# Two transformer blocks on eight cores: all splits of the third projection on VectorE, and the first block's masks loaded in units 4 to 13

## Chip, cores and metric

One Trainium2 chip, 8 cores, one program for all. The metric is device time in microseconds (us) of the slowest core, as a median over runs.

## The reference

`reference` runs two different transformer blocks, one after the other, on 256 tokens of width 2048 in fp32. Cut to what matters here:

```python
def first_block(x, ...):
    h = rms_norm(x, attn_norm)
    p = h @ w_in                                  # 2048 -> 5632, "w_in"
    a_u, a_v, b_b, b_c, b_x, q, k, v = split(p)
    y_a = spatial_gating(a_u, a_v, sgu_w, sgu_b)  # tril(sgu_w) mixes tokens, + sgu_b
    y_b = short_gated_conv(b_b, b_c, b_x, conv_w)
    y_c = dilated_mixture(q, k, v, q_norm, k_norm)  # normed heads, masked scores
    x = x + concat(y_a, y_b, y_c) @ w_out
    return x + square(relu(rms_norm(x, mlp_norm) @ w_mlp_in)) @ w_mlp_out

def second_block(x, ...):
    p = rmsnorm(x, norm1) @ w_in_2                # 2048 -> 5376, "w_in2"
    z, q, k, v = split(p)
    y = concat(rwkv7_bidir(z, ...), axial_gqa(q, k, v, ...))
    x = x + y @ w_out_2
    x = x + peer_ffn(rmsnorm(x, norm2), ...)      # top-k experts, gathered rows
    return rmsnorm(x, normf)
```

`rwkv7_bidir` starts with a token shift (each channel gets a share of the token before and after), makes decays and rates with small matmuls, and normalises its keys `kk` per head.

## The kernel before

Every core computes all of the projections; weights stream from HBM in blocks of 128x1024 fp32 words (512 KB). The projections form five stages, listed in `STAGES`: w_in (44 units of 2 blocks), w_out, mlp_in, mlp_out and w_in2 (42 units of 2 blocks). Blocks are numbered through; w_in2 begins at block 376. Below, blocks and units of w_in2 are counted from its own start.

A block passes through four engines. SyncE (SP) loads it into the ring `wring` of 4 slots (line 412) once the split of the block four places earlier is done. ScalarE casts it to bf16, the high part (`split_block`, line 437), after waiting for the load and for TensorE to have used the block four earlier. VectorE subtracts, which gives the low part (`split_block`, line 772; a tensor_tensor with both inputs in SBUF). TensorE multiplies with three bf16 matmuls for each of the block's eight 128x128 tiles (lines 1395 to 1397), so 24 matmuls a block: high by high, high by low, low by high. The first `RAW` = 6 blocks are not split; TensorE takes them in fp32 (line 1393).

Each engine's program is an order written out by hand. `for_units` gives the order on ScalarE and VectorE: for unit u first `split` of blocks 2u + 4 and 2u + 5, then `take_out(u)`, and a stage's other work hangs in `take_out` by unit number. TensorE's `product` starts unit u when unit u - 2 was taken (`freed`), waits for each block's low part (`lo_part`), and calls `after(u)` behind the unit.

In w_in2, `take_z` (VectorE) scales the product out of PSUM (line 1082), then calls `shift_z` (lines 957 and 960, two scalar_tensor_tensor that read SBUF twice) for the unit before, and more by number: `keys`, `summed_keys` (16, 17), `key_norm_root` (18; line 1036), `key_norm_factor` (20; a Newton step and line 1041, which sets `hr_ready`), `key_norm` (22; line 1046), `decayed_keys` (23; lines 1067, 1068), `rates_times_keys` (24; lines 1062, 1063), line 1125 (25), `swap_chunks` (26; lines 995 to 998). ScalarE's `scale_z` scales a copy (line 550), which `shift_z` waits for, and makes the root of the key norm at unit 18 behind a table load (line 561). TensorE's `between(21)` waits for `hr_ready` and spreads the key norms over the partitions with 8 fp32 matmuls of 8 rows, each in two passes (line 1516); line 1436 is the same for the query and key norms of the first block, after unit 16 of w_in. Units 20 to 27 of w_in2 are 129 tokens wide, not 256.

Who makes the low part is set by a list: for the 14 blocks of `POOL_BLOCKS` (of blocks 40 to 59, two of each three, from 40 on: 40, 41, 43, 44, 46, 47, 49, 50, 52, 53, 55, 56, 58, 59) GpSimd does it (line 716), with the semaphore `lo_pool`; `split_mine` leaves them out on VectorE. They are split in units 18 to 27. GpSimd waits only for the high part. Behind them on GpSimd stand two products (line 720) and the masks of the recurrence.

At the start ScalarE issues four loads right after the root of the first norm (lines 469 to 472): the score mask `dmask` (768 KB), `sgu_w` (512 KB), `sgu_b` (256 KB) and `cst_sel` (272 KB, selectors for head sums). Their readers: GpSimd multiplies `sgu_w` with its triangle (line 696; used after unit 36), TensorE waits for `cst_sel` after unit 12 (line 1427), VectorE for `dmask` from unit 22 on (line 865), and `sgu_b` is read in unit 37.

After w_in2 come the recurrence in five groups, the output projection and experts' query with weights from `w_tail`, and 64 gathers of expert rows.

Of the kernel before, what the change touches and what calls it, by code (L numbers as in the profile page):

```python
# [52 lines left out]
RING = 4  # L53
# [7 lines left out]
UNIT0, BLOCK0 = {}, {}  # L61
# [4 lines left out]
    _u += _n  # L66
    _b += _n * _per

POOL_BLOCKS = [BLOCK0["w_in2"] + 40 + k for k in range(20) if k % 3 < 2]
UNITS = {n: u for n, u, _ in STAGES}  # L70
PER = {n: p for n, _, p in STAGES}
BLOCKS = _b
# [1 line left out]
RAW = 6  # L74
# [4 lines left out]
LATE = 30  # L79
# [23 lines left out]
def build(nc, A):  # L103
    V, S_, PE, G_ = nc.vector, nc.scalar, nc.tensor, nc.gpsimd
    with ExitStack() as ctx:
        def sb(name, words):
            return ctx.enter_context(nc.sbuf_tensor(name, [P, words], F32))

        def sem(name):
            return ctx.enter_context(nc.semaphore(name))  # L110
# [8 lines left out]
        aux = sb("aux", 2816)  # L119
# [7 lines left out]
        wv = wring[:, :].rearrange("p (s k n) -> p s k n", s=RING, k=HALF)  # L127
        sv = sring[:, :].bitcast(BF16).rearrange("p (s v k n) -> p s v k n", s=RING, v=2, k=HALF)
# [9 lines left out]
        def words(base, n, inner=None, buf=arena):  # L138
            v = buf[:, base:base + n]
            return v if inner is None else v.rearrange("p (c t) -> p c t", t=inner)  # L140
# [13 lines left out]
        dmask = words(21504, 6 * T, T)  # L154
# [123 lines left out]
        const_in, mask_in, sguw_in = sem("const_in"), sem("mask_in"), sem("sguw_in")  # L278
        hi_done, lo_done = sem("hi_done"), sem("lo_done")
# [40 lines left out]
        fms_ready = sem("fin_mean")  # L320
        normf_in = sem("normf_in")
        restart_in, swap_done = sem("restart_in"), sem("chunks_swapped")
        lo_pool, h32_ready, xo_ready, r_swapped = sem("lo_done_pool"), sem("h32_ready"), sem("own_x"), sem("r_swapped")
        own_in = sem("own_picked")
        dl_used, sq_added = sem("state_sums_used"), sem("norm_squares_added")
        q_done = sem("decayed_r_ready")
        acc0, sq_chunk, acc_done = sem("norm_sum_zeroed"), sem("norm_squares"), sem("norm_sum")
# [23 lines left out]
        def hi_count(n):  # L351
            return n - RAW + 1


        def lo_part(n):
            if n in POOL_BLOCKS:
                return lo_pool, POOL_BLOCKS.index(n) + 1
            return lo_done, n - RAW + 1 - sum(k < n for k in POOL_BLOCKS)


        def tile_in(p):
# [8 lines left out]
        def for_units(name, split, take_out, first=0, stop=None, take_first=()):  # L370
            b0, n, per = BLOCK0[name], UNITS[name], PER[name]
            for u in range(first, stop or n):
                if u in take_first:
                    take_out(u, u % 2)
                for j in range(per):
                    k = b0 + per * u + j + RING
                    if RAW <= k < BLOCKS:
                        split(k)
                if u not in take_first:
                    take_out(u, u % 2)  # L380
# [50 lines left out]
        def _(act):  # L431
# [34 lines left out]
            norm_root(0)  # L466
            act.wait_ge(const_in, 32)
            S_.preload_act_table(ACT.Copy)
            act.dma_start(words(21504, 1536), A["dmask"]).then_inc(mask_in, 16)
            act.dma_start(words(23040, 1024), A["sgu_w"]).then_inc(sguw_in, 16)  # L470
            act.dma_start(words(24064, 512), A["sgu_b"]).then_inc(mask_in, 16)
            act.dma_start(words(2048, 544, buf=aux), A["cst_sel"]).then_inc(mask_in, 16)


            def first_mixing(u, r):
                if u == 11:
                    act.wait_ge(freed, 12)
                    S_.activation(qk_sq, pT[:, 0:12], ACT.Square).then_inc(sq_heads, 1)
                if u == 14:
                    act.wait_ge(hm_ready, 1)  # L480
                    S_.activation(hsr, hsm, ACT.Abs_reciprocal_sqrt).then_inc(hrt_ready, 1)
                    S_.preload_act_table(ACT.Exp)
                if u == 20:
                    for tt in range(2):
                        act.wait_ge(tr_ready, tt + 1)
                        S_.activation(vtok_c[:, tt, 0:512], ps[:, 4 + 2 * tt, :], ACT.Copy).then_inc(tr_freed, 1)
                        S_.activation(vtok_c[:, tt, 512:768], ps[:, 5 + 2 * tt, 0:256], ACT.Copy).then_inc(tr_freed, 1)
                if u in EXP_AT:
                    group = EXP_AT.index(u)
                    act.wait_ge(negm_ready, group + 1)  # L490
                    for n in range(4 * group, 4 * group + 4):
                        c = n % 2 * 12 + n // 2
                        S_.activation(PR[:, n], PR[:, n], ACT.Exp, bias=a_negm[:, c:c + 1],
                                      accum_out=a_den[:, c:c + 1]).then_inc(exp_ready, 1)
                if u == 31:
                    act.wait_ge(exp_ready, 24)
                    S_.activation(a_ln, a_den, ACT.Ln).then_inc(ln_ready, 1)
                if u == 32:
                    act.wait_ge(lse_ready, 1)
                    S_.activation(a_e, a_e, ACT.Exp).then_inc(alpha_ready, 1)  # L500
                    S_.preload_act_table(ACT.Copy)
                if u == 35:
                    for tt in range(2):
                        act.wait_ge(tr_ready, tt + 3)
                        S_.activation(vtok_a[:, tt], ps[:, 6 + tt, :], ACT.Copy).then_inc(tr_freed, 1)
                if 35 <= u < 41:
                    for hd in (2 * (u - 35), 2 * (u - 35) + 1):
                        act.wait_ge(pt_ready, hd + 1)
                        if hd >= 2:
                            act.wait_ge(pv_ready, hd - 1)  # L510
                        S_.activation(PTs[:, hd % 2], ps[:, 2 + hd % 2, :], ACT.Copy).then_inc(pt_copied, 1)
                if u == UNITS["w_in"] - 1:
                    split_y(0, 3, 1, 2)
# [101 lines left out]
            for g in range(5):  # L615
# [11 lines left out]
                for l in range(5):  # L627
# [7 lines left out]
                    u = late_unit(g, l)  # L635
# [56 lines left out]
        def _(pool):  # L692
# [18 lines left out]
                        G_.tensor_tensor(n_acc, n_acc, n_sq[:, r], ALU.add).then_inc(acc_done, 1)  # L711
            squares(1, "w_out")
            squares(2, "mlp_out")
            for n in POOL_BLOCKS:
                pool.wait_ge(hi_done, hi_count(n))
                G_.tensor_tensor(sv[:, n % RING, 1], wv[:, n % RING], sv[:, n % RING, 0], ALU.subtract).then_inc(lo_pool, 1)
            pool.wait_ge(e_ready, 3)
            pool.wait_ge(r_swapped, 1)
            for n in OWN_SLOTS:
# [40 lines left out]
        def _(v):  # L760
# [9 lines left out]
            def split_block(n):  # L770
                v.wait_ge(hi_done, hi_count(n))
                V.tensor_tensor(sv[:, n % RING, 1], wv[:, n % RING], sv[:, n % RING, 0], ALU.subtract).then_inc(lo_done, 1)  # L772
# [70 lines left out]
            def first_mixing(u, r):  # L843
# [18 lines left out]
                        V.scalar_tensor_tensor(pT[:, 2 * j:2 * j + 2], pT[:, 2 * j:2 * j + 2], col("q_norm" if j < 3 else "k_norm"),  # L862
                                               ps[:, 2 + j, :].rearrange("p (c t) -> p c t", t=T), ALU.mult, ALU.mult).then_inc(bc_used, 1)
                if 22 <= u < 30:
                    v.wait_ge(mask_in, 48)
                    for m in range(3 * (u - 22), 3 * (u - 22) + 3):
                        q, odd = m // 2, m % 2
                        hd, qt = 2 * (q // 2) + odd, q % 2
                        c, w = qt * 12 + hd, T
                        v.wait_ge(sc_ready, m + 1)  # L870
                        V.tensor_tensor_reduce(out=PR[:, 2 * hd + qt, 0:w], in0=ps[:, 2 + m % 6, 0:w], in1=dmask[:, 2 * (hd // 4) + qt, 0:w],
                                               scale=HD ** -0.5, scalar=LOWEST, op0=ALU.add, op1=ALU.max, accum_out=a_mx[:, c:c + 1]).then_inc(sc_used, 1)
                        if m % 4 == 3:
                            v.wait_ge(sc_used, m + 1)
                            h = hd - 1
                            V.tensor_scalar(a_negm.rearrange("p (q h) -> p q h", q=2)[:, :, h:h + 2], a_mx.rearrange("p (q h) -> p q h", q=2)[:, :, h:h + 2],
                                            -1.0, None, ALU.mult).then_inc(negm_ready, 1)
# [16 lines left out]
                if 33 <= u < 39:  # L894
                    for hd in (2 * (u - 33), 2 * (u - 33) + 1):
                        for qt in range(2):
                            n, c = 2 * hd + qt, qt * 12 + hd
# [235 lines left out]
                    V.scalar_tensor_tensor(pT2[:, R0:R0 + 8, third], pT2[:, R0:R0 + 8, third], unswapped, tb, ALU.mult, ALU.add).then_inc(r_swapped, 1)  # L1133
                    v.wait_ge(r_swapped, 1)

            def split_mine(n):
                if n not in POOL_BLOCKS:
                    split_block(n)
            for_units("w_in2", split_mine, take_z, 0, LATE)
            v.wait_ge(r_swapped, 1)  # L1140
            v.wait_ge(mask2_in, 16)

# [48 lines left out]
            for g, slot in enumerate(ORDER):  # L1191
# [16 lines left out]
                for l in range(5):  # L1208
# [4 lines left out]
                    u = late_unit(g, l)  # L1213
# [142 lines left out]
        def _(pe):  # L1356
# [66 lines left out]
            def first_mixing(u):  # L1423
                if u == RAW // 2 - 1:
                    pe.wait_ge(h_ready, KD)
                if u == 12:
                    pe.wait_ge(mask_in, 48)
                    pe.wait_ge(sq_heads, 1)
                    for c in range(12):
                        g = c // 4  # L1430
                        ins = mm(ps[0:8, 2 + g // 2, (g % 2) * T:(g % 2 + 1) * T], sel8[:, c % 4], qk_sq[:, c], start=c % 4 == 0, stop=c % 4 == 3)
                    ins.then_inc(hs_ready, 1)
# [175 lines left out]
            for g, slot in enumerate(ORDER):  # L1608
# [44 lines left out]
                for l in range(5):  # L1653
# [8 lines left out]
                    u = late_unit(g, l)  # L1662
# [302 lines left out]
```

## Time and profile before

| | us |
|---|---|
| median of 3 runs | 1785.9 |
| lowest, highest | 1782.65, 1947.06 |
| the profiled execution, its time | 1788.89 |
| its span, slowest core (core 5) | 1787.1 |
| spans of the 8 cores | 1768.6 to 1787.1 |
| busy: TensorE, weight loads | 1519.9, 1270.8 |
| busy: VectorE, ScalarE, GpSimd | 972.3, 706.4, 217.0 |

Engines: PE is TensorE (PEld its weight loads), DVE VectorE, ACT ScalarE, POOL GpSimd, SP SyncE; a q behind a name (SPq, ACTq) is the engine's instruction queue, where DMAs are issued. L957 is line 957 of the kernel. A row of an engine's time begins with start and length in us. In groups, `x7 | 7.4, 1054 | 0.0` is: seven instructions, 7.4 us busy, 1054 ns each in the mean, no idle time before them. Brackets give the idle time before an instruction and what ended it. Granted clock (PEclk) 1.00 is 2.4 GHz, 0.50 is 1.2 GHz.

### The profile page before, as it was taken

Reading aid. Unit: us, or ns where it says so; the run is one execution under the profiler, and the core shown is the slowest. Engines: PE = TensorE matmul, PEld = TensorE weight load, DVE = VectorE, ACT = ScalarE, POOL = GpSimd, SP = SyncE. Lnnn points to the kernel's source line nnn. Section 1 sums busy time; section 2 is a strip of 40 time slices with the busy share of each in tenths; the row PEclk is TensorE's granted clock in tenths of the full one; section 3 lists DMA queues with packets and bytes.
Section 4 is the critical chain, followed back from the end, with each engine's and each line's share of the span. In section 5 each row is a group of like instructions: output and inputs, shape, how many; then the busy total and the mean of one; then the engine's idle time right before and its main releaser. Section 6 shows DMA issues by size and latency. Waiting matters only on the chain.

```text
span 1787.1 us, 35597 instructions; the slowest of 8 cores (1768.6 to 1787.1 us)
## 1 busy us (share of the span) xinstructions
PE 1519.9 (85%) x15706; PEld 1270.8 (71%) x15706; DVE 972.3 (54%) x1352; ACT 706.4 (40%) x997; POOL 217.0 (12%) x190
## 2 busy tenths in 40 slices
PE   6999998999999999999999998997798888532233
PEld 5878876888888888788888887976688785110000
DVE  5546666666656565454444446687855552254433
ACT  4434634455555555444444444664444342110000
POOL 0000000220000000000000000004623220032331
PEclk9989999999999999999999999897899999655555
DMA  8745543666666666566666667344533316989997
GB/s 244 224 129 178 177 142 118 205 201 199 201 201 202 205 200 201 182 201 200 202 201 201 201 201 250 118 150 138 162 120 120 107 47 223 347 280 338 338 341 269
DMA packets 85034, 355.74 MB, mean 199 GB/s; under 512 B 9232, under 2 KB 11664, under 8 KB 72336
## 3 DMA queue, kind: packets, MB, share of 16 engines
q1 hardware_dynamic: 71856, 277.42, 50.0%
q0 software_dynamic: 9216, 67.11, 11.0%
q10 hardware_dynamic: 3808, 8.93, 1.7%
q8 instruction: 124, 2.03, 0.5%
q14 instruction: 30, 0.25, 0.0%
HBM read 353.16 MB, written 0.26 MB: 198 GB/s over the span
## 4 chain that ended last, share of the span: by engine, by line
PE 69%; DMA 14%; DVE 10%; ACT 3%; issue 3%; SPq 0%; POOL 0%; ACTq 0%; POOLq 0%; DVEq 0%
PE ps L1395 19%; PE ps L1396 19%; PE ps L1397 19%; DMA arena<-in_u_tab,arena 5%; PE ps L1644 4%; DMA arena<-in_v_tab,arena 4%; DMA hbuf<-in_w_tail 3%; DVE sring L772 2%; DMA wring<-in_w_in 2%; ACT sring L437 1%; DVE arena L1336 1%; PE ps L1574 1%; PE ps L1502 1%; PE ps L1794 1%; PE ps L1393 1%
## 5 line engine op out<-in xcount | busy, mean ns | idle before, releaser
L772 DVE TENSOR_TENSOR sring<-wring,sring 128x1024 bf16<-128x1024 f32 x440 | 538.9, 1232 | 532.9 <-ACT sring L437 532.1
L1395 PE MATMUL ps<-hbuf,sring 128*128 128x256 bf16 (+1 forms) x2352 | 624.3, 270 | 25.9 <-DVE aux L1082 22.7
L437 ACT ACTIVATE sring<-wring 128x1024 bf16<-128x1024 f32 x454 | 473.3, 1052 | 398.8 <-PE ps L1397 375.3
L1396 PE MATMUL ps<-hbuf,sring 128*128 128x256 bf16 (+1 forms) x2352 | 624.0, 270 | 0.0
L1397 PE MATMUL ps<-hbuf,sring 128*128 128x256 bf16 (+1 forms) x2352 | 623.6, 270 | 0.0
L1395 PE MATMUL ps<-arena,sring 128*128 128x256 bf16 x1280 | 349.6, 273 | 8.5 <-DVE arena L796 4.5
L1396 PE MATMUL ps<-arena,sring 128*128 128x256 bf16 x1280 | 349.6, 273 | 0.0
L1397 PE MATMUL ps<-arena,sring 128*128 128x256 bf16 x1280 | 349.5, 273 | 0.0
L1395 PEld LDWEIGHTS ps<-hbuf,sring 128*128 128x128 bf16 x2352 | 234.5, 100 | 60.7 <-DVE aux L1082 26.0
L1397 PEld LDWEIGHTS ps<-hbuf,sring 128*128 128x128 bf16 x2352 | 234.5, 100 | 24.5
L1396 PEld LDWEIGHTS ps<-hbuf,sring 128*128 128x128 bf16 x2352 | 234.3, 100 | 24.2
L1794 PE MATMUL ps<-arena 128*32 128x512 f32 x256 | 59.7, 1034 | 139.6 <-DMA arena<-in_v_tab,arena 78.8
L1794 PEld LDWEIGHTS ps<-arena 128*32 128x32 f32 x256 | 7.0, 142 | 192.1 <-DVE arena L1340 130.3
L1395 PEld LDWEIGHTS ps<-arena,sring 128*128 128x128 bf16 x1280 | 125.5, 98 | 23.9 <-DVE arena L933 4.3
L1397 PEld LDWEIGHTS ps<-arena,sring 128*128 128x128 bf16 x1280 | 125.5, 98 | 14.7
L1396 PEld LDWEIGHTS ps<-arena,sring 128*128 128x128 bf16 x1280 | 125.5, 98 | 14.7
L1336 DVE CUSTOM_DVE_ANT_0 arena<-arena 128x2048 f32<-128x2048 f32 x32 | 73.4, 2294 | 99.6 <-DMA arena<-in_u_tab,arena 99.1
L1644 PE MATMUL ps<-arena 64*64 64x64 f32 x2400 | 83.1, 227 | 21.1 <-DVE arena L1207 11.6
L1644 PEld LDWEIGHTS ps<-arena 64*64 64x64 f32 x2400 | 78.4, 142 | 28.8 <-issue 15.7
L702 POOL MEMSET aux<- 128x256 f32 x2 | 0.6, 312 | 605.9 <-DVE aux L942 334.1
L680 ACT ACTIVATE arena<-arena 128x4 f32<-128x4 f32 x8 | 1.6, 205 | 176.6 <-DVE arena L1336 176.6
L707 POOL TENSOR_TENSOR aux<-xT 128x256 f32<-128x256 f32 x32 | 24.8, 776 | 382.7 <-DVE xT L802 382.7
(364 smaller groups left out, 1241.8 us busy)
## 6 DMA issues: line engine op xcount, KB each, us to landing
wring<-in_w_in SPq DMA_DIRECT2D x172, 512.0 KB, 4.2
wring<-in_mlp_in SPq DMA_DIRECT2D x128, 512.0 KB, 4.2
wring<-in_mlp_out SPq DMA_DIRECT2D x128, 512.0 KB, 3.8
wring<-in_w_out SPq DMA_DIRECT2D x32, 512.0 KB, 4.2
wring<-in_w_tail SPq DMA_DIRECT2D x10, 1024.0 KB, 13.6
hbuf<-in_w_tail SPq DMA_DIRECT2D x10, 1024.0 KB, 16.9
sring<-in_w_tail SPq DMA_DIRECT2D x8, 1024.0 KB, 17.1
xT<-in_w_tail SPq DMA_DIRECT2D x4, 1024.0 KB, 15.0
```

The source lines that it names most:

```text
L437: S_.activation(sv[:, n % RING, 0], wv[:, n % RING], ACT.Copy).then_inc(hi_done, 1)
L707: G_.tensor_tensor(n_sq[:, r], x3[:, 2 * i + r], x3[:, 2 * i + r], ALU.mult).then_inc(sq_chunk, 1)
L772: V.tensor_tensor(sv[:, n % RING, 1], wv[:, n % RING], sv[:, n % RING, 0], ALU.subtract).then_inc(lo_done, 1)
L1336: V.tensor_tensor_reduce(out=junk, in0=rows[:, e % GATHERS], in1=hb, scale=1.0, scalar=0.0, op0=ALU.mult, op1=ALU.add, accum_out=dots[:, j ...
L1393: ins = mm(out, wv[:, b % RING, k], h32[:, kt], start=first, stop=last)
L1395: mm(out, sv[:, b % RING, 0, k], hi(kt)[:, at], start=first, stop=False)
L1396: mm(out, sv[:, b % RING, 0, k], lo(kt)[:, at], start=False, stop=False)
L1397: ins = mm(out, sv[:, b % RING, 1, k], hi(kt)[:, at], start=False, stop=last)
L1502: ins = mm(ps[:, 2 + i % 6, at:at + t1 - t0], lora[:, n, w, c * P:(c + 1) * P], pT2[:, unit, t0:t1], start=True, stop=True)
L1574: ins = mm(ps[TO * q:TO * q + TO, bank, 0:tile.shape[-1]], lhs, tile[:, q], start=first, stop=last)
L1644: ins = mm(out[b:b + HD, (c % 4) * HD:(c % 4 + 1) * HD], lhs[b:b + HD], rhs[b:b + HD], start=True, stop=True)
L1794: ins = mm(ps[TO * q:TO * q + TO, 0, :], gelu_spread[:, j], rows[:, e % GATHERS, 512 * q:512 * q + 512], start=j == 0, stop=j == SLOTS - 1)
```

## The change

`POOL_BLOCKS`, `lo_pool` and GpSimd's loop over them go; VectorE splits every block, in the order of blocks. The four loads move from before the first unit into ScalarE's `first_mixing`, one each in units 4, 6, 9 and 13, behind that unit's two casts; `cst_sel` gets a semaphore of its own, `sel_in`.

```diff
-POOL_BLOCKS = [BLOCK0["w_in2"] + 40 + k for k in range(20) if k % 3 < 2]
...
+        sel_in = sem("sel_in")
...
         def lo_part(n):
-            if n in POOL_BLOCKS:
-                return lo_pool, POOL_BLOCKS.index(n) + 1
-            return lo_done, n - RAW + 1 - sum(k < n for k in POOL_BLOCKS)
+            return lo_done, n - RAW + 1
...
             S_.preload_act_table(ACT.Copy)
-            act.dma_start(words(21504, 1536), A["dmask"]).then_inc(mask_in, 16)
-            act.dma_start(words(23040, 1024), A["sgu_w"]).then_inc(sguw_in, 16)
-            act.dma_start(words(24064, 512), A["sgu_b"]).then_inc(mask_in, 16)
-            act.dma_start(words(2048, 544, buf=aux), A["cst_sel"]).then_inc(mask_in, 16)
...
             def first_mixing(u, r):
+                if u == 4:
+                    act.dma_start(words(2048, 544, buf=aux), A["cst_sel"]).then_inc(sel_in, 16)
+                if u == 6:
+                    act.dma_start(words(23040, 1024), A["sgu_w"]).then_inc(sguw_in, 16)
+                if u == 9:
+                    act.dma_start(words(24064, 512), A["sgu_b"]).then_inc(mask_in, 16)
+                if u == 13:
+                    act.dma_start(words(21504, 1536), A["dmask"]).then_inc(mask_in, 16)
...
-            for n in POOL_BLOCKS:
-                pool.wait_ge(hi_done, hi_count(n))
-                G_.tensor_tensor(sv[:, n % RING, 1], wv[:, n % RING], sv[:, n % RING, 0], ALU.subtract).then_inc(lo_pool, 1)
...
-                    v.wait_ge(mask_in, 48)
+                    v.wait_ge(mask_in, 32)
...
-            def split_mine(n):
-                if n not in POOL_BLOCKS:
-                    split_block(n)
-            for_units("w_in2", split_mine, take_z, 0, LATE)
+            for_units("w_in2", split_block, take_z, 0, LATE)
...
                 if u == 12:
-                    pe.wait_ge(mask_in, 48)
+                    pe.wait_ge(sel_in, 16)
```

## Rows read from the trace of the kernel before

**Rows 1.** The page: its first line, and the DMA issues of the first stage
```profile
span 1787.1 us, 35597 instructions; the slowest of 8 cores (1768.6 to 1787.1 us)
...
wring<-in_w_in SPq DMA_DIRECT2D x172, 512.0 KB, 4.2
...
arena<-in_dmask ACTq DMA_DIRECT2D x1, 768.0 KB, 7.2
```

**Rows 2.** The start: waits, issue of block 7, its cast, windows (PE, PEld, DVE, ACT, POOL busy)
```profile
PE ps L1395 <- DVE sring L772: 2.8, 2, 2.2
...
27.42 0.33 SPq L412 DMA_DIRECT2D wring<-in_w_in  x1
...
36.84 1.06 ACT L437 ACTIVATE sring<-wring 128x1024 bf16<-128x1024 f32 x1 [7.83 <-DMA wring<-in_w_in]
...
36.99:39.21 2.22, 0.00 (x1) 0.00 (x1) 1.28 (x2) 0.91 (x1) 0.00 (x0) 1.00 0.89 304
39.21:45.00 5.79, 5.20 (x47) 4.45 (x48) 3.98 (x5) 4.23 (x4) 0.00 (x0) 1.00 0.65 212
```

**Rows 3.** Windows and chain of waits, 1204.9 to 1276.5 us (units 18 to 27 of w_in2)
```profile
1204.90:1276.50 71.60, 52.28 (x516) 46.52 (x513) 58.49 (x58) 30.76 (x36) 35.56 (x14) 0.79 0.50 155
...
by line: issue 19.2%; PE ps L1516 10.0%; DVE arena L957 10.0%; DVE arena L960 7.5%; DVE sring L772 5.2%; ACT sring L437 4.5%; DVE arena L1125 3.9%; PE ps L1395 3.8%; DVE aux L1082 3.7%; DVE arena L998 3.7%; PE ps L1397 3.6%; PE ps L1396 3.6
```

**Rows 4.** VectorE's instructions by line and shape, 1209.5 to 1277 us
```profile
L772 DVE TENSOR_TENSOR sring<-wring,sring 128x1024 bf16<-128x1024 f32 x6 | 8.6, 1440 | 12.4 <-ACT sring L437 12.3
L957 DVE SCALAR_TENSOR_TENSOR arena<-aux,par,arena 128x128 f32<-128x128 f32 x7 | 7.4, 1054 | 0.0
L960 DVE SCALAR_TENSOR_TENSOR arena<-aux,par,arena 128x255 f32<-128x255 f32 x3 | 4.9, 1650 | 0.1
L957 DVE SCALAR_TENSOR_TENSOR arena<-aux,par,arena 128x255 f32<-128x255 f32 x3 | 4.5, 1503 | 0.0
L960 DVE SCALAR_TENSOR_TENSOR arena<-aux,par,arena 128x127 f32<-128x127 f32 x6 | 3.9, 642 | 0.2
...
L997 DVE SCALAR_TENSOR_TENSOR arena<-arena,tail_cst 128x512 f32<-128x512 f32 x1 | 2.7, 2659 | 0.0
L1068 DVE TENSOR_TENSOR arena<-xT,arena 128x512 f32<-128x512 f32 x1 | 2.6, 2609 | 0.0
L998 DVE SCALAR_TENSOR_TENSOR arena<-arena,tail_cst 128x512 f32<-128x512 f32 x1 | 2.6, 2608 | 0.0
...
L1041 DVE TENSOR_SCALAR arena<-arena 8x512 f32<-8x512 f32 x1 | 2.2, 2228 | 0.0
...
L1063 DVE TENSOR_TENSOR arena<-xT,arena 128x512 f32<-128x512 f32 x1 | 0.7, 683 | 0.0
```

**Rows 5.** Single lines over the whole span: min/median/max in ns
```profile
L957 DVE SCALAR_TENSOR_TENSOR arena<-aux,par,arena x30: 334/475/2022, 1087.3 to 1399.8; 128x255 f32<-128x255 f32 x20, 128x128 f32<-128x128 f32 x10
...
L997 DVE SCALAR_TENSOR_TENSOR arena<-arena,tail_cst x2: 754/1706/2659, 1182.3 to 1271.2; 128x512 f32<-128x512 f32 x2
...
L716 POOL TENSOR_TENSOR sring<-wring,sring x14: 2122/2302/4790, 1206.9 to 1273.3; 128x1024 bf16<-128x1024 f32 x14
```

**Rows 6.** VectorE's order of time: a pair of splits, and the split of block 48
```profile
1202.63 2.36 DVE L772 TENSOR_TENSOR sring<-wring,sring 128x1024 bf16<-128x1024 f32 x2
...
1241.33 1.23 DVE L772 TENSOR_TENSOR sring<-wring,sring 128x1024 bf16<-128x1024 f32 x1 [8.63 <-ACT sring L437]
```

**Rows 7.** TensorE at line 1516, and windows around lines 1516 and 1436 (columns as rows 2)
```profile
1230.24 7.19 PE L1516 MATMUL ps<-arena,aux 8*128 8x256 f32 x16 [5.34 <-DVE arena L1041]
...
1230.20:1237.40 7.20, 7.16 (x17) 5.19 (x18) 2.46 (x3) 0.40 (x1) 1.97 (x1) 0.50 0.46 146
1237.40:1242.10 4.70, 4.70 (x45) 4.70 (x45) 0.78 (x1) 1.06 (x1) 0.00 (x0) 0.50 0.00 0
117.60:119.60 2.00, 2.00 (x9) 1.69 (x10) 2.00 (x2) 0.32 (x1) 0.00 (x0) 0.92 0.31 94
119.60:126.60 7.00, 7.00 (x18) 5.04 (x17) 0.54 (x2) 0.00 (x0) 0.00 (x0) 0.50 0.49 150
```

More of the change, by code:

```diff
@@ L322, in build @@
         restart_in, swap_done = sem("restart_in"), sem("chunks_swapped")
-        lo_pool, h32_ready, xo_ready, r_swapped = sem("lo_done_pool"), sem("h32_ready"), sem("own_x"), sem("r_swapped")
+        h32_ready, xo_ready, r_swapped = sem("h32_ready"), sem("own_x"), sem("r_swapped")
         own_in = sem("own_picked")
+        sel_in = sem("sel_in")
         dl_used, sq_added = sem("state_sums_used"), sem("norm_squares_added")
```

## The prediction

> **What bounds the kernel now.** I read the page first. The profiled execution has a span of 1787.1 us on its slowest core [rows 1] and a time of 1788.9 us; 1.8 us lie around the span, and the median of the three runs shown is 1785.9 us, 3.0 us below this execution. All sums below are made against the span and then moved to the median. TensorE carries most of the chain, so an edit pays only where TensorE waits. The change touches two stretches, and I read the windows, the waits and the chain of those two alone.
>
> The first is the start. There TensorE waits twice, 2.8 us together, for VectorE's split of a weight block [rows 2]. The split was late because the block was: block 7 is issued at 27.42 us and ScalarE starts its cast at 36.84 us, after 7.83 us of idle time that a DMA ended. So the load took about 9.4 us where the median load of this stage takes 4.2 us [rows 1, 2]. In between the four mask loads (1808 KB, the largest 768 KB) were being moved; the DMA engines are busy 0.89 of the gap at 36.99 us.
>
> The second is the middle of the third projection, 1204.9 to 1276.5 us, where GpSimd makes its 14 splits [rows 3]. TensorE is busy 52.3 of 71.6 us and its mean granted clock is 0.79; VectorE is busy 58.5 us. The chain there runs through small VectorE instructions: lines 957 and 960 alone hold 17.5% of it. The same instruction of line 957 lasts 0.334 or 0.475 us undisturbed (two widths) and up to 2.022 us at worst, and the long ones all lie in this stretch [rows 4, 5]. GpSimd's split lasts 2.1 us at least and 2.3 us in the median [rows 5]. A VectorE instruction with two SBUF inputs that meets one ends when the GpSimd split ends: this is what the lengths say.
>
> **Part 1, the 14 splits: what VectorE gets back.** Busy time less count times undisturbed length, by form [rows 4, 5]: line 957 narrow, 7.4 - 7 x 0.334 = 5.1 us; line 957 wide, 4.5 - 3 x 0.475 = 3.1; line 960 wide, 4.9 - 3 x 0.475 = 3.5, and narrow, 3.9 - 6 x 0.334 = 1.9 (for line 960 I take the lengths of 957, its twin); lines 997 and 998, 2.66 + 2.61 - 2 x 0.754 = 3.8; line 1068, 2.61 less the 0.68 of line 1063 (same shape) = 1.9; line 1041, 2.23 less 0.7 (as many elements a partition as line 1063) = 1.5; the kept splits, 8.6 - 6 x 1.23 = 1.2. Sum 22.0 us in 13 instructions.
>
> **What VectorE gets to do.** Two splits in a row take 2.36 us [rows 6], so 14 cost 14 x 1.18 = 16.5 us. VectorE's own load in the stretch thus falls by 5.5 us rather than rising. Bounds: if none of the long instructions shortens, it rises by 16.5 us; the rows are near the other end, since every long one lies beside a split of GpSimd.
>
> **Where it lies on the path.** I split the stretch at TensorE's line 1516 (16 matmuls with 8 rows, after unit 21), which waits 5.34 us for line 1041 [rows 7].
> Up to line 1041: five held instructions (two wide 957, two wide 960, 1041) give 3.1 + 3.5 + 1.5 = 8.1 us back, and four splits (blocks 40, 41, 43, 44) are added, 4.7 us: 3.4 us gained. ScalarE's table load for the root, which must follow the take of unit 18, moves later behind the two new splits; following its order costs some 0.4 us. I take 3.0.
> After it: VectorE next idles 8.63 us until the split of block 48 [rows 6]. In this hole lie the new splits 46 and 47 and one held 957 (1.7 us), all free. Beyond it 22.0 - 8.1 - 1.7 = 12.2 us come back and eight splits (49, 50, 52, 53, 55, 56, 58, 59) cost 9.4 us. But split 49 now stands ahead of the take of unit 22, and it can't start before TensorE has ended unit 22 and ScalarE has cast the block: 1.06 + 1.18 = 2.2 us of new wait, with the take, the shifts and the key norm queued behind it and TensorE's unit 24 waiting for that take. 12.2 - 9.4 - 2.2 = 0.6; I take 0.5, with 0 and 2.8 as ends.
>
> **The clock.** Line 1516 and its 7.2 us run at 0.50 of the clock, that is 1.2 GHz, and so does the next unit until 1242.10 [rows 7]. Both fell there after TensorE had stood idle. With the wait of 5.34 us cut to about 2, line 1516 may start at 2.4 GHz, where it would take half, 3.6 us. It will probably not stay there: the same kind of block in the first stage begins at a clock of 0.92 in its first two microseconds and falls to 0.50 for the remaining 7.0 with TensorE busy throughout [rows 7]. So I take 2.0 of the 3.6 us, and 1.0 of the 2.4 us that the slow 4.7 us of unit 22 hold. Ends: 0 and 6.0. Part 1 in sum: 3.0 + 0.5 + 3.0 = 6.5 us, between 3.0 and 11.8.
>
> **Beside the page.** For these stalls the Trainium skill (SBUF — State Buffer, "Who interferes with whom") gives a lock: a VectorE instruction with two SBUF inputs and a GpSimd one that reads SBUF share a port pair, and whichever is second is fully blocked. By that rule the trace agrees: 2.0 us where 0.334 is the undisturbed length [rows 5], and all 22.0 us would come back.
>
> **Part 2, the masks.** At the start all four loads go. Blocks 7, 8 and 9 then land in about 4.2 us; block 7 at 31.6 us, cast and split by 34.1, while TensorE wants it only at 36.99 [rows 1, 2]. Block 8 is issued once TensorE has read block 4, and TensorE wants it one block after block 7; with a load of 4.2 us in place of one twice as long its split is done by then. So both waits go: 2.8 us, ends 0 and 2.8. What is added: four DMA issues on ScalarE's queue in units 4, 6, 9 and 13. Each stands behind two casts and holds ScalarE for under a microsecond; ScalarE waits for TensorE between casts, as the ring of four blocks is full, and the loads come one at a time. The largest takes 7.2 us at present among the others [rows 1]; if it delayed one weight block by that, the two blocks held ahead (24 matmuls each; 47 take 5.20 us [rows 2], so 5.3 us for the two) would cover most of it, and 1.9 us of wait would show: 0 to 2 us for each of the two larger loads, and I take 0, as alone each moves faster. GpSimd's mask multiply (line 696) waits for sgu_w and moves to unit 6 or 7, where it can hold a VectorE split once by 1.3 us; slack of VectorE covers it. Its product is needed in unit 36. Moving the last mask to unit 13 leaves nine units until line 865 reads it.
>
> **The sum.** 1787.1 - 6.5 - 2.8 = 1777.8 us of span, 1779.6 with what lies around it, and less the 3.0 us to the median 1776.6. The tail is loads and gathers that start from TensorE's and VectorE's events, so they move along; I leave half a microsecond for what is lost there: 1777.0.
>
> **Rivals.**
> *A, VectorE becomes the bound.* The long instructions are long for another reason, and VectorE simply gets 14 more splits. Of the 16.5 us two splits fall in the idle 8.63, 14.1 stay and the take of unit 22 adds 2.2; less 2.8 at the start: 1785.9 + 13.5 = 1799.4. It decides as soon as less than the 16.5 us added comes back. For it: VectorE is busy 58.5 of 71.6 us already [rows 3]. Against: thirteen long ones, none longer than a GpSimd split plus itself. The Trainium skill (Perfetto Trace Analysis, "Optimizing Scalar/DVE Operations") allows some offload to GpSimd where VectorE is saturated, which would speak against this change, and adds in the same place that between these two it might not help; the rows bear out the second half. Chance 0.07.
> *B, only the start pays.* VectorE gains, but new stalls (the take of unit 22, low clock after other gaps, the shared stretch from 1276.5 on) eat it: 1785.9 - 2.8 = 1783.1. For it: part 1 beyond line 1516 nets only 0.5 us. Chance 0.20.
> *C, the clock comes back.* Line 1516 and unit 22 run at 2.4 GHz: 3.0 us more than I take, and further units gain as well: 1774 and below, to 1770. Against: the first stage's block. Chance 0.15.
> *D, the masks collide with the ring* in units 4 to 13 and cost 4 us: 1781 with part 1 as forecast. Chance 0.03.
> The forecast itself has 0.55.
>
> **How the numbers follow.** The range from 1769 to 1786 holds C, the forecast, B and D; it leaves out A, a worse B and the spread of the runs (the lower two of three are 1782.65 and 1785.9). Two per cent of 1785.9, about what a measurement of this kernel can tell from no change, is 35.7 us; no case but an unforeseen one reaches it: faster 0.01, same 0.97, slower 0.02.
>
> **What would show it.** Right: no wait of TensorE for the split of blocks 7 or 8 and a load of 4 to 5 us; lines 957, 960, 997, 998 and 1068 at their undisturbed lengths in units 18 to 26; line 1041 ending about 3 us sooner against unit 18's start; a take of unit 22 that comes after split 49. Wrong: line 957 still at 2.0 us, or a wait of TensorE in units 6 to 15 that a DMA ends, or line 1516 starting no earlier. The size hangs most on the clock in line 1516's block: at 0.50 throughout, expect 1780; at 1.00, 1773.

## The result, and the profile after

The changed kernel takes 1776.4 us in the median against 1786.1 us for the kernel before in the same runs, 9.7 us less. The ratio of the two is 0.995 with a 95% interval of 0.9936 to 0.9964, so the change saves 0.5%, between 6.4 and 11.4 us. That is clear of the measurement's noise and far below two per cent. Single executions of any version have taken up to about 220 us more with one die at a lower clock; the ratios leave those out.

The span of the profiled execution is 1774.2 us on its slowest core (core 4), where 1787.1 us stood [rows 1]. One profile is not enough to place 10 us among eight cores that differ by 18, so I cut each core's span at the first start of five groups of matmuls (bf16 products, norm spread of the first block, key sums and key norm spread of the second, first matmul of the recurrence's inverse) and took the mean over the eight cores:

| step (us, mean of 8 cores) | before | after | after, a second profile |
|---|---|---|---|
| first bf16 matmul to first norm spread | 83.0 | 81.0 | 81.5 |
| to the key sums (no edit touches it) | 1078.0 | 1074.7 | 1077.5 |
| key sums to key norm spread | 32.2 | 28.65 | 28.65 |
| key norm spread to first inverse matmul | 53.7 | 51.4 | 51.5 |
| to the end of the span | 498.5 | 498.3 | 498.1 |

Below, "the start" is the first row of this table, and "the two steps of the third projection" are its third and fourth rows.

The three steps that the edits touch give back 2.0 + 3.5 + 2.3 = 7.8 us (7.4 in the second profile). The long middle step varies from 1074.7 to 1078.9 us over the twelve profiles of this case with the same code in it, so its 3.3 us are scatter and no effect. The last step varies as well, from 496.8 to 503.9 us.

The start. ScalarE's order of time and SP's queue, core 4 after:

```profile
26.98 0.33 SPq L410 DMA_DIRECT2D wring<-in_w_in  x1
...
31.87 1.06 ACT L435 ACTIVATE sring<-wring 128x1024 bf16<-128x1024 f32 x1 [3.79 <-DMA wring<-in_w_in]
34.42 1.06 ACT L435 ACTIVATE sring<-wring 128x1024 bf16<-128x1024 f32 x1 [1.49 <-DMA wring<-in_w_in]
38.58 1.06 ACT L435 ACTIVATE sring<-wring 128x1024 bf16<-128x1024 f32 x1 [3.10 <-DMA wring<-in_w_in]
```

Block 7 is cast 4.9 us after its issue, not 9.4 [rows 2], and TensorE no longer waits for its split. A smaller wait has come up behind it (TensorE's waits, 30 to 200 us):

```profile
PE ps L1391 <- DVE arena L839: 1.1, 1, 1.1
PE ps L1432 <- DVE arena L777: 0.8, 1, 0.8
```

Line 839 is VectorE's take of a unit. It stands behind the splits of the next two blocks, whose loads queue behind each other while the ring catches up; six of the eight cores show it, 0.4 to 1.1 us, and in the second profile of this kernel again six, 0.2 to 2.5 us.

The third projection. VectorE's instructions by line and shape from 1208 to 1269.7 us, the same stretch as in [rows 4], which reaches one narrow line 957 farther (line numbers are one lower here):

```profile
L771 DVE TENSOR_TENSOR sring<-wring,sring 128x1024 bf16<-128x1024 f32 x20 | 23.6, 1219 | 13.7 <-ACT sring L435 13.6
...
L959 DVE SCALAR_TENSOR_TENSOR arena<-aux,par,arena 128x127 f32<-128x127 f32 x6 | 2.1, 351 | 0.2
L956 DVE SCALAR_TENSOR_TENSOR arena<-aux,par,arena 128x128 f32<-128x128 f32 x6 | 2.0, 340 | 0.0
L959 DVE SCALAR_TENSOR_TENSOR arena<-aux,par,arena 128x255 f32<-128x255 f32 x3 | 1.5, 484 | 0.1
L956 DVE SCALAR_TENSOR_TENSOR arena<-aux,par,arena 128x255 f32<-128x255 f32 x3 | 1.4, 476 | 0.0
...
L996 DVE SCALAR_TENSOR_TENSOR arena<-arena,tail_cst 128x512 f32<-128x512 f32 x1 | 0.8, 751 | 0.0
...
L1067 DVE TENSOR_TENSOR arena<-xT,arena 128x512 f32<-128x512 f32 x1 | 0.7, 686 | 0.0
...
L1040 DVE TENSOR_SCALAR arena<-arena 8x512 f32<-8x512 f32 x1 | 0.4, 416 | 0.0
```

Every mean is now that of one undisturbed instruction: 340 ns where 1054 ns stood, 484 where 1650 stood. The splits in the stretch are 20 instead of 6, and yet VectorE is busy for less, as the windows between the takes of units 17 and 27 show (1204.9 to 1276.5 before [rows 3]). The second and third windows are the key norm spread (line 1512) and unit 22:

```profile
1203.40:1269.70 66.30, 49.85 (x516) 45.20 (x513) 52.12 (x72) 30.66 (x36) 0.00 (x0) 0.79 0.45 159
1225.20:1231.60 6.40, 6.40 (x17) 4.62 (x18) 2.99 (x5) 0.40 (x1) 0.00 (x0) 0.56 0.59 221
1231.60:1236.30 4.70, 4.70 (x45) 4.70 (x46) 0.80 (x1) 1.06 (x1) 0.00 (x0) 0.51 0.01 3
```

66.3 us instead of 71.6, VectorE busy 52.1 instead of 58.5, the granted clock 0.79 as before. The norm spread and its wait, from TensorE's order of time, answer to [rows 7]:

```profile
1225.17 6.43 PE L1512 MATMUL ps<-arena,aux 8*128 8x256 f32 x16 [1.89 <-DVE arena L1040]
```

The wait fell from 5.34 to 1.89 us, but the spread itself only from 7.19 to 6.43 us on this core, at a clock of 0.56, and unit 22 still ran at 0.51. Over the eight cores the first and the last of these 16 matmuls start 6.6 us apart before, and 5.2 after (5.5 in the second profile).

### The profile page after: what moved, and what is told of

Same layout as the page of the kernel before. It is cut to its first block, busy times and chain, and to the rows that moved or that the text cites. A ratio compares the mean times of both kernels' runs of the same rounds, so it can differ in the third digit from the quotient of the medians.

```text
span 1774.2 us, 35598 instructions; the slowest of 8 cores (1756.2 to 1774.2 us)
## 1 busy us (share of the span) xinstructions
PE 1520.2 (86%) x15706; PEld 1272.7 (72%) x15706; DVE 967.2 (55%) x1366; ACT 706.5 (40%) x997; POOL 182.8 (10%) x176
## 4 chain that ended last, share of the span: by engine, by line
PE 70%; DMA 13%; DVE 11%; ACT 3%; issue 3%; POOL 0%; SPq 0%; ACTq 0%; POOLq 0%; DVEq 0%
PE ps L1391 19%; PE ps L1392 19%; PE ps L1393 19%; DMA arena<-in_u_tab,arena 5%; PE ps L1640 4%; DMA arena<-in_v_tab,arena 4%; DVE sring L771 3%; DMA hbuf<-in_w_tail 2%; ACT sring L435 2%; DMA wring<-in_w_in 1%; DVE arena L1332 1%; PE ps L1570 1%; PE ps L1389 1%; PE ps L1790 1%; PE ps L1498 1%
## 5 line engine op out<-in xcount | busy, mean ns | idle before, releaser
L771 DVE TENSOR_TENSOR sring<-wring,sring 128x1024 bf16<-128x1024 f32 x454 | 554.7, 1230 | 532.3 <-ACT sring L435 531.5
L527 ACT ACTIVATE aux<-aux 128x256 f32<-128x256 f32 x64 | 26.7, 417 | 103.3 <-DVE aux L941 103.3
```

Of the source, the lines that this page charges most:

```text
L527: S_.activation(sqr[:, r], rl[:, r], ACT.Square)
```

## The experiments

**One part at a time.** The masks alone, on the kernel before:

```diff
-            act.dma_start(words(21504, 1536), A["dmask"]).then_inc(mask_in, 16)
...
             def first_mixing(u, r):
+                if u == 4:
+                    act.dma_start(words(2048, 544, buf=aux), A["cst_sel"]).then_inc(sel_in, 16)
...
```

> The kernel before with the four mask loads moved to units 4, 6, 9 and 13; GpSimd keeps its 14 splits. My theory: TensorE's stretch from its first bf16 matmul to the norm spread of the first block (line 1436 before) is 81.0 us in the mean over the cores instead of 83.0, since blocks 7 to 9 land on time; the third projection is as before (32.2 and 53.7 us for its two steps). Time 2.0 us below the kernel before. Rival (all gain is in the splits): no change, 83.0 us in that stretch. Rival (the loads collide with the ring): a DMA wait of TensorE in units 4 to 15, time not below the kernel before.

Measured: the start 80.9 us (83.0 before), the two steps of the third projection 32.2 and 53.5 us. Line 957 (962 in this kernel) has its long instructions still:

```profile
L962 DVE SCALAR_TENSOR_TENSOR arena<-aux,par,arena x30: 333/474/2022, 1083.1 to 1392.3; 128x255 f32<-128x255 f32 x20, 128x128 f32<-128x128 f32 x10
```

The ratio to the kernel before is 0.9994 (0.9978 to 1.0011): the 2 us are seen at the start, and can't be told from none in the whole time, whose interval is 6 us wide.

The splits alone, the changed kernel with the four loads back at the start:

```diff
             S_.preload_act_table(ACT.Copy)
+            act.dma_start(words(21504, 1536), A["dmask"]).then_inc(mask_in, 16)
...
             def first_mixing(u, r):
-                if u == 4:
-                    act.dma_start(words(2048, 544, buf=aux), A["cst_sel"]).then_inc(sel_in, 16)
...
```

> The changed kernel with the four mask loads back at the start; VectorE makes all splits. My theory: the step from the key sums to the key norm spread takes 28.6 us instead of 32.2, the step from there to the first inverse matmul 50.5 to 53.1 instead of 53.7; in sum 5.8 us, so the time is 5 to 7 us below the kernel before, and the wait of about 2 us at the start is there again. Rival (VectorE is the bound and only the masks paid): not below the kernel before.

Measured: the start 82.5, the two steps 28.6 and 51.9 us; in sum 5.9 us below the kernel before, ratio 0.997 (0.9958 to 0.9983). TensorE waits for a late split again (core 1, 30 to 80 us):

```profile
PE ps L1387 <- DVE sring L767: 1.5, 1, 1.5
```

The two parts add, within 0.4 us: 2.3 and 5.9 us of the steps apart, 7.8 together. The splits carry about three quarters. Between two profiles of one kernel the start differs by as much as 0.5 us, so the 0.5 us that this run shows there, where nothing was changed, is scatter.

**Is it GpSimd that made VectorE's instructions long?** The changed kernel, with GpSimd given work that nobody needs at the points where it made its splits; first one that reads SBUF twice:

```diff
             squares(2, "mlp_out")
+            pool.wait_ge(xo_ready, 1)
+            for i, n in enumerate([BLOCK0["w_in2"] + 40 + k for k in range(20) if k % 3 < 2]):
+                pool.wait_ge(hi_done, hi_count(n))
...
+                G_.tensor_tensor(BD, blockones.unsqueeze(1).to_broadcast([P, 8, P]), ident.unsqueeze(1).to_broadcast([P, 8, P]), ALU.subtract).then_inc(beside, 1)
```

> The changed kernel, with 14 products of two SBUF inputs (128x1024 fp32, constants into a region that nobody reads before it is cleared) put on GpSimd at the same points where it made its splits; nothing waits for them but GpSimd's own later work. My theory (a VectorE instruction with two SBUF inputs is held until a reading GpSimd instruction ends): VectorE's short instructions on lines 956 and 959 last up to 2.0 us again, about 20 us are held in units 18 to 27, and since VectorE now also makes the 14 splits the two steps of the third projection take about 14 to 20 us more than in the changed kernel; time near 1794, above the kernel before. Rival (the long instructions had another cause, such as who writes the low part): lines 956 and 959 stay at 0.34 to 0.48 us and the time stays at 1776.

Measured: 1807.6 us, ratio 1.0127 (1.0107 to 1.0147), the two steps 39.3 and 69.7 us: 28.9 us more than the changed kernel in the two. By lines over the whole span (956 and 959 are 964 and 967 here), and by form from 1200 to 1295 us, core 4:

```profile
L964 DVE SCALAR_TENSOR_TENSOR arena<-aux,par,arena x30: 334/474/2348, 1088.5 to 1418.9; 128x255 f32<-128x255 f32 x20, 128x128 f32<-128x128 f32 x10
L967 DVE SCALAR_TENSOR_TENSOR arena<-aux,par,arena x30: 349/484/2445, 1089.0 to 1419.3; 128x255 f32<-128x255 f32 x20, 128x127 f32<-128x127 f32 x10
...
L779 DVE TENSOR_TENSOR sring<-wring,sring 128x1024 bf16<-128x1024 f32 x21 | 39.9, 1933 | 12.7 <-ACT sring L436 12.6
```

The same VectorE instructions, on the same data, are long again, up to 2.4 us, and this time the splits as well: 21 of them at 1933 ns instead of 1219, 15.0 us by themselves. My 14 to 20 us were too few mainly for that: I had carried over what was held before, when VectorE had only a few splits that could be held. GpSimd's added products are also longer than its splits were, 3142 ns in the mean against a median of 2302 ns; how the 28.9 us divide between the two was not measured.

The same with a GpSimd instruction that only writes:

```diff
+                for j in range(2):
...
+                    G_.memset(BD, 0.0).then_inc(beside, 1)
```

> As the run with reads, but with 28 memsets of 128x1024 fp32 (two for each product) that write SBUF and read nothing. If the hold comes from reading on both sides, VectorE's lines keep their lengths (0.34 and 0.48 us) and the time is that of the changed kernel, 1776 within 3 us. If any busy GpSimd holds VectorE, lines 956 and 959 stretch towards 1 us each and the time rises by 5 to 10 us.

Measured: 1776.8 us, ratio 0.9966 (0.9948 to 0.9984), the two steps 28.8 and 51.4 us. GpSimd was busy for 26.8 us with the 28 memsets; VectorE's lines (965 and 968 here) did not stretch at all, 477 and 485 ns at most. A pair of splits that ran while four memsets did took 2.33 us, as long as undisturbed ones (lines 3 to 5, core 4):

```profile
L965 DVE SCALAR_TENSOR_TENSOR arena<-aux,par,arena x30: 328/472/477, 1084.6 to 1390.1; 128x255 f32<-128x255 f32 x20, 128x128 f32<-128x128 f32 x10
L968 DVE SCALAR_TENSOR_TENSOR arena<-aux,par,arena x30: 350/484/485, 1085.1 to 1390.5; 128x255 f32<-128x255 f32 x20, 128x127 f32<-128x127 f32 x10
...
1222.94 4.20 POOL L723 MEMSET xT<- 128x1024 f32 x4 [2.23 <-ACT sring L436]
...
1223.54 0.62 DVE L1049 TENSOR_SCALAR arena<-arena 8x512 f32<-8x512 f32 x1
1224.09 2.33 DVE L780 TENSOR_TENSOR sring<-wring,sring 128x1024 bf16<-128x1024 f32 x2
```

So a GpSimd that only writes costs VectorE's instructions with two SBUF inputs nothing, and a GpSimd that reads SBUF costs them whole instructions. The Trainium skill says both (SBUF — State Buffer, "Who interferes with whom"): two SBUF inputs on VectorE contend with a GpSimd instruction that reads SBUF, not with one that only writes it. By that rule the two runs agree.

One instruction lies outside "two inputs". Line 1041 of the kernel before, a tensor_scalar, has one SBUF input and was held all the same: 2.23 us on every core, and 2.45 us beside the added reads, where the changed kernel takes 0.42. Beside the memsets it took 0.61 to 0.62 us on every core (line 1049 above), and the step that it ends is 28.8 to 28.9 us instead of 28.6 to 28.7. So writes were not quite free: they cost this one instruction 0.2 us.

**Fewer splits on GpSimd.** 7 of the 14:

```diff
-POOL_BLOCKS = [BLOCK0["w_in2"] + 40 + k for k in range(20) if k % 3 < 2]
+POOL_BLOCKS = [BLOCK0["w_in2"] + 40 + k for k in range(0, 20, 3)]
```

> The masks as in the changed kernel, and 7 blocks (40, 43, 46, 49, 52, 55, 58) instead of 14 split on GpSimd. If each GpSimd split holds VectorE for longer (1.6 us in the mean, 22.0 over 14) than the 1.18 us that it saves, the two steps of the third projection lie between the changed kernel (28.6 and 51.4 us) and before (32.2 and 53.6): about 30.4 and 52.5, time 1779 to 1780. Rival (a few splits on GpSimd are a gain, only too many are a loss): the two steps in sum below 80.0 us, time below 1776.

Measured: the two steps 31.6 and 52.8 us, 84.4 in sum: 4.4 of the 5.8 us that lie between no block (80.1) and 14 (85.9). The whole time was measured too few times for a ratio; its lowest was 1785.8 us, where 1779 to 1780 were expected and the kernel before had 1786.1 at the lowest on the same chip. The rival falls, as neither 7 nor 14 blocks on GpSimd were a gain; but halfway was wrong too: half of the blocks bring three quarters of the loss. In the step up to the key norm spread two blocks (40, 43) cost 3.0 us, nearly what four had cost (3.5); how the loss goes with the number and place of the splits was not followed further.

**Why four loads beside the ring cost nothing.** All four in unit 4:

```diff
-                if u == 6:
+                if u == 4:
                     act.dma_start(words(23040, 1024), A["sgu_w"]).then_inc(sguw_in, 16)
...
```

> The changed kernel with all four mask loads in unit 4 (1808 KB back to back, when the ring has just caught up). My theory of why units 4, 6, 9 and 13 cost nothing is that the ring's blocks held ahead cover one mask at a time; 1808 KB at about 300 GB/s are 6 us and should break through that cover: TensorE waits 1 to 3 us between 45 and 65 us for a split that came late, and the stretch from the first bf16 matmul to the first block's norm spread takes 82 to 84 us instead of 81.0. Rival (the start hurts only because the ring is empty then): 81.0 us, no wait.

Measured: the start 82.5 us, and seven of eight cores wait 1.3 to 3.3 us between 30 and 80 us; core 6:

```profile
PE ps L1391 <- DVE arena L839: 3.1, 2, 2.8
```

The ratio is 0.9976 (0.9944 to 1.0008), which can't tell this kernel from the changed one; the step can. The profiles with the loads one at a time have 80.9 to 81.5 us there, so four at once cost 1.0 to 1.6 us, most of the 2.0 us that part 2 brings. So the spacing is what hides them; whether four at once in a later unit would cost as much was not tried.

**What the clock held back.** The changed kernel with matmuls that nobody reads, in the two places where TensorE stood idle:

```diff
+            def keep_busy(n):
+                for _ in range(n):
+                    mm(ps[:, 7, 0:T], h_hi[:, 0, 0:P], h_hi[:, 0], start=True, stop=True)
...
             def between(u):
+                if u in (20, 21):
+                    keep_busy(36 if u == 20 else 30)
```

> The changed kernel with 36 matmuls of 128x256 bf16 behind unit 20 and 30 behind unit 21 of the third projection, into a bank that nobody reads, so that TensorE does not stand idle before unit 21 and before the norm spread. They add no result. My theory (the clock took the part of the gain that I had put at 3 us): the granted clock stays at 1.00 until the norm spread begins, unit 21 takes 3.2 us, the norm spread 3.6 to 5 us on every core, and the second step is 50.5 us or less on every core (mean 51.4 in the changed kernel): 1 to 2 us less. Rival (VectorE sets the pace whatever the clock): both steps unchanged. Rival (the added matmuls are late): the first step is longer than 28.7 us.

Measured: the two steps 28.6 and 49.3 us, ratio 0.9943 (0.9922 to 0.9964). Windows of core 4, ahead of the norm spread, the spread, and unit 22:

```profile
1213.00:1224.10 11.10, 9.89 (x112) 8.66 (x110) 9.28 (x15) 7.25 (x9) 0.00 (x0) 1.00 0.49 161
1224.20:1227.80 3.60, 3.60 (x16) 2.84 (x16) 2.99 (x5) 0.40 (x1) 0.00 (x0) 1.00 0.52 175
1227.80:1231.00 3.20, 3.20 (x32) 3.19 (x32) 0.00 (x0) 0.39 (x1) 0.00 (x0) 0.52 0.69 252
```

The spread takes 3.6 us at 1.00, where the changed kernel needs 6.4 on this core, and the step behind it is 2.2 us shorter in the mean. The clock then still falls, in unit 22: after a spread in which TensorE was busy throughout. Six cores took 48.8 to 48.9 us, two 50.5. These 2.2 us were the clock's, not VectorE's. The step up to the spread, whose end VectorE sets, did not change.

**What is late next.** TensorE's waits after the change name GpSimd's two products before the recurrence:

```profile
PE ps L1599 <- POOL arena L719: 1.9, 1, 1.9
```

```diff
-            for n in OWN_SLOTS:
-                G_.tensor_tensor(AQ[:, :, n, 1], pT2[:, R0:R0 + 8, P:P + CK], EE[:, :, n * CK:(n + 1) * CK], ALU.mult).then_inc(q_done, 1)
...
                     v.wait_ge(r_swapped, 1)
+                    v.wait_ge(e_ready, 3)
+                    for n in OWN_SLOTS:
+                        V.tensor_tensor(AQ[:, :, n, 1], pT2[:, R0:R0 + 8, P:P + CK], EE[:, :, n * CK:(n + 1) * CK], ALU.mult).then_inc(q_done, 1)
```

> The changed kernel with GpSimd's two products of decays (line 719, 2.2 us each) made by VectorE in unit 27. VectorE pays 2 x 0.68 us; its four splits of units 28 and 29 are no longer held (3.44 and 3.08 us a pair instead of 2.36, 1.8 us), and TensorE's wait of 1.9 us for line 719 goes. By the hold theory the step from the norm spread to the first inverse matmul falls by 1.5 to 2.5 us from 51.4 us, and the chain behind it by 0.4 us. Rival: the recurrence's start is set by VectorE's take of unit 29, and less than 0.5 us comes back.

Measured: the two steps 28.6 and 49.4 us, ratio 0.9946 (0.9925 to 0.9968). Order of time in units 27 to 29 on core 4, first the changed kernel, then this run:

```profile
1272.61 3.44 DVE L771 TENSOR_TENSOR sring<-wring,sring 128x1024 bf16<-128x1024 f32 x2
...
1276.31 3.08 DVE L771 TENSOR_TENSOR sring<-wring,sring 128x1024 bf16<-128x1024 f32 x2
...
1272.72 4.45 POOL L719 TENSOR_TENSOR arena<-arena 128x512 f32<-128x512 f32 x2 [193.29 <-DVE arena L1132]
...
1266.87 1.29 DVE L1134 TENSOR_TENSOR arena<-arena 128x512 f32<-128x512 f32 x2
1268.08 2.35 DVE L769 TENSOR_TENSOR sring<-wring,sring 128x1024 bf16<-128x1024 f32 x2
...
1270.68 2.35 DVE L769 TENSOR_TENSOR sring<-wring,sring 128x1024 bf16<-128x1024 f32 x2
```

Two products in 1.3 us instead of 2 x 2.2, and both pairs of splits at 2.35 us, where they took 3.44 and 3.08 beside GpSimd. The step from the key norm spread on is 2.1 us shorter, as expected. The 0.4 us expected in the chain behind it can't be seen in the last step's scatter.

**Both together:**

> Both edits in one kernel: the added matmuls behind units 20 and 21, and the two decay products on VectorE. If the two gains are of different waits they add: the step from the norm spread to the first inverse matmul was 51.4 us in the changed kernel, 49.2 with the added matmuls alone and 49.4 with the products alone; together 46.9 to 47.5 us, with the first step still 28.7. Time 3.5 to 4.5 us below the changed kernel, near 1772. Rival (the added matmuls only let TensorE wait elsewhere): 48.5 us or more.

> The changed kernel itself, beside the version with both edits on one chip. My theory: 9 to 10 us below the kernel before, steps 81.0, 28.7 and 51.4 us in the mean over the cores.

Measured beside each other: the two steps 28.65 and 47.1 us against 28.65 and 51.5 us, so 4.4 us less where 3.9 to 4.5 were expected; the gains add. The ratios to the kernel before are 0.993 (0.9892 to 0.9967) and 0.9957 (0.9942 to 0.9971). They overlap, and the medians over all runs are the same (1776.9 and 1776.8 us), where about 1772 was expected for both edits. For the changed kernel by itself 9 to 10 us were expected below the kernel before; the ratio gives 7.7, between 5.2 and 10.4. In the two profiles the last step is 500.4 us with both edits and 498.1 without, inside its scatter, so whether half of the gain is lost there stays open. That the version with both edits is faster than the changed kernel is shown for the step on every core (46.7 to 48.5 us against 50.5 to 52.2), and not for the whole time.

## Why the prediction was right, and where its steps were off

The time (1777.0 forecast, 1776.4 measured) and its two causes hold: GpSimd's splits held VectorE for longer than they saved it, and the mask loads made early weight blocks late. Single terms were off:

- *VectorE gets back 22.0 us and gives 16.5.* Right in kind and nearly in size: busy time from take 17 to take 27 fell by 58.5 - 52.1 = 6.4 us, where 5.5 were worked out. Line 1040 undisturbed is 0.416 us, not the 0.7 taken from another line of that width. That GpSimd's reading is the cause is shown by the pair of runs with reads and with writes. The reason given, two SBUF inputs on VectorE, does not cover line 1041, which has one and was held too. Rival A falls: it needed less than 16.5 us to come back.
- *3.0 us up to the norm spread.* It is 3.5 on every core, in all kernels without GpSimd splits (28.6 to 28.9 us) but the one whose GpSimd reads beside them. The chain was followed rightly, ScalarE's table load included: the root starts 0.36 us after VectorE's take of the head sums has ended, behind the table load, where it started 0.03 us after it before (0.4 had been taken off). Most of the missing 0.5 us is line 1041, which gave back 1.8 us and not 1.5. The take and the root, before and after:

```profile
1214.16 0.67 DVE L1036 TENSOR_SCALAR arena<-ps 8x512 f32<-8x512 f32 x1
...
1214.86 0.63 ACT L561 ACTIVATE arena<-arena 8x512 f32<-8x512 f32 x1 [2.98 <-DVE arena L1036]
...
1211.60 0.67 DVE L1035 TENSOR_SCALAR arena<-ps 8x512 f32<-8x512 f32 x1
...
1211.33 1.28 ACT L563 ACT_TABLE_LOAD   x1
1212.63 0.63 ACT L563 ACTIVATE arena<-arena 8x512 f32<-8x512 f32 x1
```

- *0.5 us beyond, and the take of unit 22 behind split 49.* The order came as written: in VectorE's order of time split 49 starts after 1.11 us of idle time and the take follows it.

```profile
1237.84 1.23 DVE L771 TENSOR_TENSOR sring<-wring,sring 128x1024 bf16<-128x1024 f32 x1 [1.11 <-ACT sring L435]
1238.98 0.29 DVE L1081 TENSOR_TENSOR aux<-ps,aux 128x129 f32<-128x129 f32 x1
```

- *3.0 us from the clock* was too much; this is the step that failed. Everything from the norm spread on gave 2.3 us, where 3.5 were forecast (0.5 and these 3.0). The 16 matmuls gave 1.4 us in the mean over the cores (1.0 in the second profile) where I took 2.0, and cores differ: four gained 0.6 to 1.6 us, with a norm spread of 5.6 to 6.5 us from first to last start, and four gained 3.2, with one of 4.3 to 4.6. Unit 22 was slow on core 4 as before. I had looked at the wait before the norm spread and not at the one before unit 21, which the change makes longer: 3.9 us on every core before, 4.6 after. Unit 21 itself ran at half the clock in both (0.50 and 0.56 of full speed). The run with added matmuls filled both waits, so which of the two costs the clock is open; that the clock cost the missing gain is shown. I had written 1780 for a clock of 0.50 throughout the spread: core 4 ran at 0.56 there, and the time was 1776.4. TensorE's waits from 1190 to 1245 us, before and after, and unit 21's windows:

```profile
PE ps L1395 <- DVE aux L1082: 4.2, 2, 3.9
...
PE ps L1391 <- DVE aux L1081: 7.5, 3, 4.6
...
1219.30:1225.00 5.70, 5.38 (x48) 5.12 (x48) 5.63 (x6) 2.40 (x3) 4.08 (x2) 0.50 0.68 191
...
1218.30:1223.20 4.90, 4.79 (x48) 4.70 (x48) 4.83 (x9) 2.91 (x5) 0.00 (x0) 0.56 0.68 232
```

- *2.8 us at the start* was 2.0. The waits for splits went; what I did not follow is the next block's load, behind which a take of VectorE stands, so that TensorE waits 0.4 to 1.1 us for it. 2.8 was also the figure of the slowest core, where others had 1.0 to 2.5.
- *The masks cost 0 in their new places*: right as far as it shows. Up to 200 us TensorE's one wait for line 839 is over, on each core of this profile that has it, before the first of the four loads is issued, and the other waits of that stretch stood there before as well. Four at once do cost, as the reason given asks. GpSimd's multiply with the triangle holds one split, as was written, and nobody waits for it:

```profile
63.70 2.35 POOL L698 TENSOR_TENSOR arena<-arena,tail_cst 128x1024 f32<-128x1024 f32 x1 [63.24 <-DMA arena<-in_sgu_w]
...
65.17 1.95 DVE L771 TENSOR_TENSOR sring<-wring,sring 128x1024 bf16<-128x1024 f32 x1 [1.06 <-ACT sring L435]
```

- *The sum* was 9.3 us from the trace. The steps give 7.8 or 7.4; the medians differ by 9.7, and the ratio allows 6.4 to 11.4. What lies from the spread on and the start were too large by 2.0 us together, the step up to the spread too small by 0.5. That the medians came within 1 us of the forecast is partly luck of the scatter.

## What to carry to other kernels

Before taking work off a busy VectorE and giving it to GpSimd, compare the same VectorE instruction's length beside and away from GpSimd's: here a split that took 1.18 us off VectorE held it for 1.6. Small instructions on a chain are hit hardest, because each can be held for a whole GpSimd instruction. And loads that nobody needs yet belong behind the first blocks of a ring, one at a time: the same bytes at once cost 1.0 to 1.6 us more.

## What I had not expected of the hardware

GpSimd and VectorE hold each other in both directions: with reads beside them VectorE's splits lasted 1933 ns in the mean instead of 1219. In the kernel before, GpSimd's first pair of splits, which starts 0.02 us after a VectorE instruction of 2.8 us with two SBUF inputs, takes 7.05 us; the pair at 1243.81, which starts beside VectorE instructions with one input in PSUM, takes 4.24 us (lines 1 to 4 below). The added products on GpSimd lasted 3142 ns (last line); how long they last alone was not measured. And in the run with added matmuls the clock fell although TensorE was busy: after 11.1 us at 1.00, and 3.6 us of the norm spread at 1.00 without a gap, unit 22 ran at 0.52. Why it fell there was not tested. 66 matmuls that compute nothing were worth 2.2 us.

```profile
1206.88 2.82 DVE L1059 TENSOR_TENSOR arena<-arena 128x2560 f32<-128x2560 f32 x1
...
1206.90 7.05 POOL L716 TENSOR_TENSOR sring<-wring,sring 128x1024 bf16<-128x1024 f32 x2 [131.34 <-ACT sring L437]
...
1243.54 2.48 DVE L1046 TENSOR_TENSOR xT<-xT,ps 128x512 f32<-128x512 f32 x4
...
1243.81 4.24 POOL L716 TENSOR_TENSOR sring<-wring,sring 128x1024 bf16<-128x1024 f32 x2 [11.64 <-ACT sring L437]
...
L722 POOL TENSOR_TENSOR xT<-cst 128x1024 f32<-128x1024 f32 x14 | 44.0, 3142 | 173.0 <-ACT sring L436 172.3
```
